# Six query tiles ahead of the memory tiles, first loads in quarters, memory squares one place later

**Profile.** How to read it: one execution, slowest core, us unless ns; L and a number is a source line. 1 busy time by engine, 2 the same in 40 slices (tenths; PEclk the granted TensorE clock), 3 DMA queues, 4 the chain that set the end, 5 groups by cost and what they waited for, 6 DMA issues and landing times.

```text
span 626.1 us, 13144 instructions; the slowest of 8 cores (621.9 to 626.1 us)
## 1 busy us (share of the span) xinstructions
PE 604.8 (97%) x4726; PEld 594.0 (95%) x4726; DVE 330.3 (53%) x660; ACT 191.2 (31%) x318; POOL 110.4 (18%) x116
## 2 busy tenths in 40 slices
PE   6999999999999999999999999999999999989995
PEld 6999989999999999899999989999998999979995
DVE  2668657565243267576446656643574554553112
ACT  1458522252323124122312412231252242311012
POOL 0000002021011113034111313311131430220002
PEclk9999899999999999999999999999999999989998
DMA  8999625964324334354433435443343633849991
GB/s 225 333 332 304 200 59 177 270 230 127 93 94 153 119 127 127 107 174 143 132 122 127 128 126 160 140 145 113 118 145 109 185 119 119 239 156 297 301 295 68
DMA packets 28735, 105.42 MB, mean 168 GB/s; under 512 B 3680, under 2 KB 5504, under 8 KB 28032
## 3 DMA queue, kind: packets, MB, share of 16 engines
q1 hardware_dynamic: 28384, 104.06, 52.8%
q10 hardware_dynamic: 288, 0.52, 0.4%
HBM read 99.72 MB, written 4.85 MB: 167 GB/s over the span
## 4 chain that ended last, share of the span: by engine, by line
PE 84%; DVE 6%; issue 4%; ACT 3%; DMA 2%; POOLq 0%; DVEq 0%; SPq 0%; ACTq 0%
PE xp L1189 33%; PE ob L1171 29%; PE xp L1171 5%; PE m L1224 4%; PE m L1217 2%; PE ob L1144 2%; PE m L1301 2%; DVE room L869 1%; DMA h_t<-x_own 1%; PE ob L1147 1%; DMA raw<-w_head 1%; DVE kv_room L1001 1%; PE xp L1144 1%; DVE kv_room L997 1%; PE xp L1204 1%
## 5 line engine op out<-in xcount | busy, mean ns | idle before, releaser
L1171 PE MATMUL ob<-u_own,raw 128*128 128x129 f32 (+1 forms) x1376 | 170.9, 278 | 4.0 <-DVE u_own L741 4.0
L1171 PEld LDWEIGHTS ob<-u_own,raw 128*128 128x128 f32 x1376 | 163.5, 193 | 7.4 <-issue 7.3
L693 POOL TENSOR_TENSOR row_lo<-raw,row_hi 128x256 fp32r<-128x256 f32 x80 | 73.3, 917 | 392.3 <-ACT row_hi L540 392.1
L1189 PE MATMUL xp<-u_hi,row_hi 128*128 128x344 f32 x480 | 108.3, 334 | 0.0
L1189 PE MATMUL xp<-u_hi,row_lo 128*128 128x344 f32 x480 | 101.6, 320 | 0.0
L1189 PE MATMUL xp<-u_lo,row_hi 128*128 128x344 f32 x480 | 101.5, 320 | 0.0
L540 ACT ACTIVATE row_hi<-raw 128x256 fp32r<-128x256 f32 x80 | 33.2, 415 | 212.3 <-PE xp L1189 207.5
L869 DVE SCALAR_TENSOR_TENSOR room<-room,par_sb 128x1028 f32<-128x1028 f32 x60 | 81.3, 1355 | 15.6 <-ACT room L560 11.4
L1189 PEld LDWEIGHTS xp<-u_lo,row_hi 128*128 128x128 f32 x480 | 80.7, 188 | 0.0
L1189 PEld LDWEIGHTS xp<-u_hi,row_lo 128*128 128x128 f32 x480 | 80.3, 188 | 0.0
L1189 PEld LDWEIGHTS xp<-u_hi,row_hi 128*128 128x128 f32 x480 | 77.2, 189 | 0.0
(11 more groups left out here) (266 smaller groups left out, 666.6 us busy)
## 6 DMA issues: line engine op xcount, KB each, us to landing
raw<-w_main SPq DMA_DIRECT2D x80, 640.0 KB, 4.7
raw<-w_out SPq DMA_DIRECT2D x44, 512.0 KB, 5.2
raw<-w_head SPq DMA_DIRECT2D x23, 512.0 KB, 10.6
x_row_sb<-x_row SPq DMA_DIRECT2D x4, 896.0 KB, 14.0
kv_room<-cs_rows SPq DMA_DIRECT2D x4, 512.0 KB, 6.5
kv_room<-mem SPq DMA_DIRECT2D x1, 1024.0 KB, 14.2
own<-keys SPq DMA_DIRECT2D x1, 1024.0 KB, 6.8
own<-vals SPq DMA_DIRECT2D x1, 1024.0 KB, 11.1
```

Source lines behind the costliest of these rows:

```text
L693: pool.tensor_tensor(row_lo[r][:], raw[t % RAW_SLOTS][:, KT * P:], row_hi[r][:].bitcast(F32), ALU.subtract).then_inc(row_low, 1)
L1171: mm = pe.matmul(bank(t)[:, 0:n], raw[t % RAW_SLOTS][:, k * P:(k + 1) * P], v, start=k == 0 and first_out(t), stop=k == KT - 1 and last_ou ...
L1189: mm = pe.matmul(xp[:, p, 0:PIECE], wt, u[:, k, p * PIECE:(p + 1) * PIECE], start=k == 0 and n == 0, stop=k == KT - 1 and n == 2)
```

**Old kernel.**

- time, median of 3 runs: 629.3 us (628.8 to 638.13)
- the profiled execution: its own time: 627.67 us
- its span, slowest core: 626.1 us (cores 621.9 to 626.1 us)
- granted TensorE clock, mean by core: 0.985 to 0.997
- PE busy: 604.8 us (97%)
- DVE busy: 330.3 us (53%)
- ACT busy: 191.2 us (31%)
- HBM read, written: 99.72 MB, 4.85 MB
- waits of PE from 0 to 85 us: for own columns 4.0, for the first operand 1.5, for the memory sums 1.1, for the row sums 0.5 us
- waits of PE from 85 us on: in the scan's products 6.7, in the last norm 0.7 us

**Task.**

```python
def mixer_layer(x, mk, mv, ...):
    u = rmsnorm(x, norm_w)
    proj = u @ w_in            # 1024 -> 4*1024 + 2048 + 3072 + 32 + 2*1024 + 3*1024 columns
    cb, cc, ch, cz, sz, sxbc, sdt, mq, mz, gr = jnp.split(proj, idx, axis=-1)
    y_a = (silu(cz) * cb * conv3(cc * ch)) @ w_a_out
    xs, bm, cm = split(silu(conv4(sxbc)))
    y, h_new = ssd_scan(xs, softplus(sdt + dt_bias), -exp(a_log), bm, cm, h0)
    y_s = gated_rmsnorm(y + d_skip * xs, sz, ssm_norm_w) @ w_s_out
    y_m = (silu(mz) * mem_attention(mq, mk, mv)) @ w_m_out
    g = sigmoid(gr)
    return x + (g[0] * y_a + g[1] * y_s + g[2] * y_m) @ w_o

mk, mv = split(rmsnorm(mem, mem_norm_w) @ w_mem_kv)   # 256 memory tokens
```

**Change tried.** Two query tiles leave the head and stand first in the main stage, where they find own columns that are already scaled, so their result is copied rather than multiplied; the gate tiles that they push out of the main stage's 80 steps go into the last stage. The own columns and the first weight tile are loaded in four parts each instead of two. The norm weights of the own columns (8 of 200 parameters) are loaded alone and first, the other parameters after the third weight tile, and the memory after the fourth weight tile instead of the fifth. ScalarE squares the memory after converting the first memory tile instead of before it. VectorE splits a memory tile before the sums over the memory squares rather than after, and TensorE's product with ones moves into the second memory tile, between its high and low products. GpSimd copies the own columns only after the own norm is done.

```diff
--- before.py
+++ after.py
@@ -53,6 +53,7 @@
 LOG1P_TERMS = 9
 WARM_UP = 8
 Y_CUT = 5
+PARTS = 4
 
 O_CB, O_CC, O_CH, O_CZ, O_SZ = 0, D, 2 * D, 3 * D, 4 * D
 O_XBC = O_SZ + INNER
@@ -71,9 +72,10 @@
 N_MAIN = PER_X * (NX - 1)
 
 
-EARLY_TILES = [("q", i) for i in range(KT)]
+N_EARLY = 6
+EARLY_TILES = [("q", i) for i in range(N_EARLY)]
 KV_TILES = [("k", i) for i in range(KT)] + [("v", i) for i in range(KT)]
-OWN_TILES = ([("mz", i) for i in range(KT)] + [("z", i) for i in range(ZT)]
+OWN_TILES = ([("q", i) for i in range(N_EARLY, KT)] + [("mz", i) for i in range(KT)] + [("z", i) for i in range(ZT)]
              + [(n, i) for i in range(KT) for n in ("ch", "cc", "cb", "cz")] + [("g", i) for i in range(3 * KT)])
 for place, i in ((9, 0), (10, 1), (25, 2), (26, 3)):
     OWN_TILES.insert(place, ("c", i))
@@ -353,12 +355,13 @@
 
 
         w_loaded = [sem(f"w_loaded{r}") for r in range(RAW_SLOTS)]
-        w_first = sem("w_first")
+        w_first = [sem(f"w_first{i}") for i in range(PARTS - 1)]
         own_done, part_done = sem("own_done"), sem("part_done")
         vec_read, act_read = sem("vec_read"), sem("act_read")
         row_high, row_low, kv_high = (sem(n) for n in ("row_high", "row_low", "kv_high"))
         kv_low = sem("kv_low")
-        own_in = [sem(f"own_in{i}") for i in range(2)]
+        own_in = [sem(f"own_in{i}") for i in range(PARTS)]
+        norm_in = sem("norm_in")
         mem_in, small_in, par_in, ones_in, consts_in = (sem(n) for n in ("mem_in", "small_in", "par_in", "ones_in", "consts_in"))
         row_in = [sem(f"row_in{i}") for i in range(4)]
         row_own = sem("row_own")
@@ -437,7 +440,7 @@
 
             return kv_low, t - T_KV + 1
 
-        halves = [slice(h * KT // 2, (h + 1) * KT // 2) for h in range(2)]
+        parts = [slice(h * KT // PARTS, (h + 1) * KT // PARTS) for h in range(PARTS)]
         columns = lambda ks: slice(ks.start * P, ks.stop * P)
         block = ctx.enter_context(nc.Block())
 
@@ -455,27 +458,29 @@
                         sp.wait_ge(row_low, old - T_MAIN + 1)
                 sp.dma_start(raw[r][:, 0:width(t)], tile_src(t)).then_inc(w_loaded[r], 16)
 
-            sp.dma_start(par[:], par_d).then_inc(par_in, 16)
-            for h in range(2):
-                sp.dma_start(x_own[:, halves[h], :], x_own_d[:, halves[h], :]).then_inc(own_in[h], 16)
+            sp.dma_start(par[:, C_NW:C_NW + KT], par_d[:, C_NW:C_NW + KT]).then_inc(norm_in, 16)
+            for h in range(PARTS):
+                sp.dma_start(x_own[:, parts[h], :], x_own_d[:, parts[h], :]).then_inc(own_in[h], 16)
             load(1)
             sp.dma_start(ones, consts_d[:, 0:P]).then_inc(ones_in, 16)
-            for t in range(2, 5):
-                load(t)
+            load(2)
+            sp.dma_start(par[:, 0:C_NW], par_d[:, 0:C_NW]).then_inc(par_in, 16)
+            sp.dma_start(par[:, C_NW + KT:], par_d[:, C_NW + KT:]).then_inc(par_in, 16)
+            load(3)
             sp.dma_start(keys_t, mem_d).then_inc(mem_in, 16)
-            for t in range(5, 10):
+            for t in range(4, 8):
                 load(t)
             sp.dma_start(consts[:, P:], consts_d[:, P:]).then_inc(consts_in, 16)
             sp.dma_start(w_dt[:], w_dt_d).then_inc(dt_in, 16)
             for i in range(4):
                 sp.dma_start(x_row[:, 2 * i:2 * i + 2, 0:PRE], x_row_d[:, 2 * i:2 * i + 2, :]).then_inc(row_in[i], 16)
-                load(2 * i + 10)
-                load(2 * i + 11)
+                load(2 * i + 8)
+                load(2 * i + 9)
             sp.dma_start(heads_sb[:], heads_d).then_inc(small_in, 16)
             sp.dma_start(valid[:], valid_d).then_inc(small_in, 16)
             sp.dma_start(hist_s[:], hist_s_d).then_inc(small_in, 16)
             sp.dma_start(hist_a[:], hist_a_d).then_inc(small_in, 16)
-            for t in range(18, NT):
+            for t in range(16, NT):
                 load(t)
                 s = t - RAW_SLOTS - T_MAIN
                 if s == 2:
@@ -568,27 +573,28 @@
                 act.activation(xc(n), cv[:, 4 + PRE:], ACT.Silu).then_inc(xc_ready, 1)
 
 
-            act.dma_start(raw[0][:, columns(halves[0])], w_head_d[0][:, columns(halves[0])]).then_inc(w_first, 16)
-            act.dma_start(raw[0][:, columns(halves[1])], w_head_d[0][:, columns(halves[1])]).then_inc(w_loaded[0], 16)
+            for h in range(PARTS):
+                act.dma_start(raw[0][:, columns(parts[h])], w_head_d[0][:, columns(parts[h])]).then_inc((*w_first, w_loaded[0])[h], 16)
             act.wait_ge(eps_set, 1)
             act.activation(small[:, 60:61], eps[:], ACT.Square).then_inc(table_in, 1)
-            for h in range(2):
+            for h in range(PARTS):
                 act.wait_ge(own_in[h], 16)
             act.activation(own_sq, x_own, ACT.Square).then_inc(own_squared, 1)
             act.wait_ge(own_summed, 1)
             act.activation(rs_own, m0[:, 0:W], ACT.Sqrt, scale=1.0 / D, bias=eps[:]).then_inc(own_root, 1)
-            act.wait_ge(par_in, 16)
+            act.wait_ge(par_in, 32)
             act.wait_ge(mem_in, 16)
             for k in range(KT):
                 act.activation(mem_hl[:, k, 0, :], keys_t[:, k, :], ACT.Copy, scale=pc_of(C_MN, k)).then_inc(mem_high, 1)
-            act.wait_ge(own_added, 1)
-            act.activation(mem_sq, keys_t, ACT.Square).then_inc(mem_squared, 1)
 
             for u in range(NT + 1):
                 s, t = u - T_MAIN, u - 1
                 kind, i = TILES[t] if t >= 0 else ("", 0)
                 if is_kv(u + 1):
                     high_kv(u + 1)
+                if u == T_KV - 1:
+                    act.wait_ge(own_added, 1)
+                    act.activation(mem_sq, keys_t, ACT.Square).then_inc(mem_squared, 1)
                 if 0 <= s + 2 < N_MAIN:
                     high_row(s + 2)
                 if t >= 0 and by_scalar(t):
@@ -681,7 +687,8 @@
 
         @block.gpsimd
         def _(pool):
-            for i in range(2):
+            pool.wait_ge(own_rs, 1)
+            for i in range(PARTS):
                 pool.wait_ge(own_in[i], 16)
             pool.tensor_copy(x_row[:, :, PRE:], x_own).then_inc(row_own, 1)
             for u in range(NT + 1):
@@ -733,12 +740,12 @@
 
             dve.memset(pc[:], 0.0).then_inc(warm_set, 1)
             dve.memset(eps[:], EPS).then_inc(eps_set, 1)
-            dve.wait_ge(par_in, 16)
-            dve.wait_ge(own_in[0], 16)
+            dve.wait_ge(norm_in, 16)
             for k in range(KT):
-                if k == KT // 2:
-                    dve.wait_ge(own_in[1], 16)
+                if k * PARTS % KT == 0:
+                    dve.wait_ge(own_in[k * PARTS // KT], 16)
                 dve.tensor_scalar(u_own[:, k, :], x_own[:, k, :], pc_of(C_NW, k), None, ALU.mult).then_inc(own_weighed[k // 4], 1)
+            dve.wait_ge(par_in, 32)
             dve.wait_ge(own_squared, 1)
             did(dve.tensor_tensor(own_sq[:, 0:4, :], own_sq[:, 0:4, :], own_sq[:, 4:8, :], ALU.add))
             settled()
@@ -788,7 +795,7 @@
                         dve.wait_ge(v_turned, i - 1)
                     read(dve.tensor_tensor(keys_t[:, i, :] if kind == "k" else v_turn[:, i % 2, :], bank(t)[:, 0:NM], rs_mem, ALU.mult))
                 elif kind == "q":
-                    read(dve.tensor_tensor(q[:, i, 0:CW], out, rs_own[:, 4:HW], ALU.mult))
+                    read(dve.tensor_tensor(q[:, i, 0:CW], out, rs_own[:, 4:HW], ALU.mult) if t < T_MAIN else dve.tensor_copy(q[:, i, 0:CW], out))
                 elif kind == "g":
                     if i == 0:
                         dve.wait_ge(sam_valued, 1)
@@ -1046,6 +1053,8 @@
             for u in range(NT + 1):
                 s, t = u - T_MAIN, u - 1
                 settled()
+                if is_kv(u + 1):
+                    low_kv(u + 1)
                 if u == T_KV:
 
                     dve.wait_ge(mem_squared, 1)
@@ -1054,8 +1063,6 @@
                     did(dve.tensor_tensor(mem_sq[:, 0:2, :], mem_sq[:, 0:2, :], mem_sq[:, 2:4, :], ALU.add))
                     settled()
                     dve.tensor_tensor(n_even[:, W:W + NM], mem_sq[:, 0, :], mem_sq[:, 1, :], ALU.add).then_inc(mem_added, 1)
-                if is_kv(u + 1):
-                    low_kv(u + 1)
                 if u == AT_MEM_SUM + 1:
                     dve.wait_ge(mem_root, 1)
                     dve.reciprocal(rs_mem, rs_mem).then_inc(mem_rs, 1)
@@ -1142,6 +1149,10 @@
                 for k in range(KT):
                     for v in range(2):
                         pe.matmul(out, chunk(kv_hi[r], k), mem_hl[:, k, v, :], start=k == 0 and v == 0, stop=False)
+                if t == T_KV + 1:
+                    pe.wait_ge(mem_added, 1)
+                    pe.wait_ge(own_root, 1)
+                    pe.matmul(m0[:, 0:NM], ones, n_even[:, W:W + NM], start=True, stop=True).then_inc(mem_summed, 1)
                 pe.wait_ge(*low_of(t))
                 for k in range(KT):
```

(12 more changed lines are left out.)

**After the run.**

| | before | after |
|---|---|---|
| time, median of 5 executions | 628.8 us | 633.57 us |
| profiled execution: its own time, span of the slowest core | 627.67, 626.1 us | 633.57, 632.0 us |
| spans of all cores | 621.9 to 626.1 us | 626.7 to 632.0 us |

The account below looks back on a forecast made before the run. TensorE was taken to bound the kernel, its head fed by transfers: 0.5 us lost ahead of the memory tiles plus 0.7 us at the sums, less some 0.5 us absorbed later, gives 0.7 us more: 630.0 us, range 627.2 to 632.6 us.

Parts of the forecast that it names:

- So the time moves only by TensorE's idle time at the head: Whole kernel: TensorE's work stays the same, so only its idle time at the head counts, 0.7 us more.
- Transfers feed the head: Head: two 512 KB tiles fewer at 351 GB/s bring TensorE's memory tiles 3.0 us earlier, near 24.6 instead of 27.64 us.
- The memory squares behind the first tile: Head, between the first two memory tiles' conversions: 1.90 us of squares; TensorE waits 1.8 us for the sums, against 1.10.
- The size of the head's loss: Head: some 0.5 us ahead of the memory tiles, another 0.7 us at the memory sums; 0.7 us more in sum.
- Later small waits: After the memory sums: small waits, such as the one for the row sum, can take in some 0.5 us of the loss.
- The way to a clearly slower time: After the memory-tile wait: TensorE at lower clock, plus longer last-scan-group wait, about 634 us; chance of over 2% slower 0.02.

Follow-up runs that it names:

- the last five runs: Kernel before, query tiles moved, z14/z15 behind convolution: 1.0045; changed kernel, eight head query tiles: 1.0017; unaltered: 1.0051; z14/z15 behind convolution: 1.0030; query behind `mz` too: 1.0019.
- the run with the order of tiles restored: Changed kernel with gate tiles z14 and z15 put behind the 32 convolution tiles, on the later chip: ratio 1.0030 (1.0019 to 1.0042) to the kernel before.

**Why the prediction was wrong.**

The prediction was 630.0 us (627.2 to 632.6 us), by an idle time in the head that grows by 0.7 us. Measured are 633.57 us and a ratio of 1.0083 (1.0054 to 1.0112).

**The step that failed: "So the time moves only by TensorE's idle time at the head", since TensorE's work stays the same.** The work did stay the same, and the main stage still grew, from 434.7 us to 436.6 us on six cores and 438.4 us on two, measured from the first to the last group of row products. This is the main cause of the slowdown: on one chip the changed kernel had a ratio of 1.0051, and with the two query tiles and two others put elsewhere in the main stage, which took these microseconds out again, 1.0019. Moving the two query tiles and nothing else brought a main stage of 436.9 us and more; all other edits without the move left it at 434.7 to 434.9 us on seven of eight cores. The longer main stage has two parts, both made by where the two query tiles were put.

- *VectorE's finish of a `cc` tile, 2.5 us of work on one of the short convolution's products, fell on the step in which it also copies a finished row tile (a projection tile for the whole sequence).* The short-convolution tiles come in groups of four and so do the steps of a row tile; two tiles ahead of them shift one period against the other. TensorE then stood 0.3 to 0.35 us at the start of four of the eight row tiles concerned. With two other tiles moved behind the convolution tiles, so that the groups stood as before, the main stage was 435.1 us on five of eight cores, and on one chip the ratio fell from 1.0051 (1.0036 to 1.0066) to 1.0030 (1.0019 to 1.0042). Copying the row tile first in VectorE's program did not help: the kernel was 2% slower than the one before the change, since the `cc` work then held up the row tile's convolution taps.
- *VectorE read the two query tiles in the first steps, where ScalarE had read the `mz` tiles.* Its low parts of the row operand (the whole sequence's columns, split for the row products) came about 1.1 us later. TensorE's fourth group of row products needs the last of them and came 0.35 us later on every core. The 4 MB of keys and values behind them were issued later too (14.58 us against 13.52 us after the first row product), and on two cores of eight, the held cores, a weight tile came so late that TensorE waited 1.4 us. With the query tiles behind the `mz` tiles as well, all eight cores had their 434.7 to 434.8 us again, and the ratio was 1.0019 (1.0006 to 1.0031). For the 0.35 us this is shown; for the held cores it is likely, but with eight query tiles in the head and the keys issued at 13.52 us one core of eight was held as well, so the late tile does not hang on the keys alone.

The time is that of the slowest core, and that was one of the two held cores: it began the main stage at 90.05 us, 1.6 us behind the median, and lost 3.7 us in it.

**Transfers feed the head: right, the size only in part.** A start of the memory tiles near 24.6 us was forecast, 3.0 us earlier than on the slowest core before. The median of the cores was 24.63 us, with 23.2 to 26.6 us across the cores, but the medians moved by 2.67 us, and the slowest core's start by 1.46 us, from 27.64 to 26.18 us; that 24.6 us was met so closely is luck. The own columns' quarters landed one after the other, the first used at 4.8 us and the last at 11.5 us on the slowest core, so the first tile began earlier and won nothing at its end.

**The memory squares behind the first tile: right.** A wait of 1.8 us for the memory sums was forecast, 1.62 us was measured.

**The size of the head's loss: too small.** The first row product came 1.85 us earlier for 3.6 us of work taken out, a loss of 1.7 us by the medians, not 0.7 us; on the slowest core it came 0.36 us earlier, a loss of 3.2 us. Later small waits did not take in any of it: the one for the row sum grew from 0.48 to 0.85 us. With the two tiles moved and nothing else the head lost only 0.5 us, and with the head's other edits alone (first loads in quarters, parameters later, memory earlier, squares later) the ratio was 1.0017 (1.0006 to 1.0029). One wait was not foreseen: the other parameters, moved behind the third weight tile, landed so late that VectorE idled 3.68 us ahead of the sum over the own squares, and TensorE 1.04 us behind it. The parameters now go in three transfers whose runs are 32, 576 and 192 bytes (8, 144 and 48 values of four bytes), and the page counts 4032 packets under 512 bytes where it counted 3680. The Trainium skill, page "DMA: Bandwidth & Descriptors", section "Specifications", gives 512 bytes as the least transfer for the full rate. No run here shows this by itself: between 5 and 10 us the slowest core moved 207 GB/s where the slowest core before had 266 GB/s, but another core of the changed kernel moved 296 GB/s, and the quarters were new as well.

**The way to a clearly slower time: not what happened.** The prediction's strongest way to about 634 us was a stretch of TensorE at its lower clock behind the longer wait ahead of the memory tiles, with a longer wait in the last scan group. The granted clock was 1.00 on all eight cores from 25 to 35 us, and TensorE's longest wait in the scan's products was 2.9 us before and after. That 634 us is near the 633.57 us measured is luck.

**What stays open.** The remaining ratio of 1.0019, about 1.2 us, is that of the head's edits together with a last stage longer by two tiles, on a chip that grants less clock there; no run parts the two. The changed kernel had a ratio of 1.0083 in its first measurement and 1.0051 on the later chip, with a main stage of 436.6 us on most cores in both; no run shows where that difference comes from. Nor is it shown why the `cc` tiles cost time at only four of eight row tiles.

**What to carry to other kernels.**

Moving equal work between stages of a full engine need not be neutral: before doing so, write down, for each step, what the other engines do in it, and see whether a periodic piece of theirs now falls on another period's deadline. A reader that waited 1.8 us for the bottleneck engine is slack of that size; 2.5 us of work put ahead of it turned the wait round at half of the places. And where a stage's head is fed by transfers, work taken out of it comes back only as fast as the transfers do.

**What the hardware showed beyond that.**

On the two chips of the last five runs TensorE was granted 0.81 to 0.98 of its full clock in most stretches of 10 us between 560 and 610 us, in the last stage, where it was busy for 10.00 of 10 us with own tiles. On the chip of the first profiles the same stretches read 1.00 on the slowest cores. In the main stage of these five runs, just as busy with row products between the own tiles, it read 1.00 on nearly all cores; in the run with the order of tiles restored two cores read 0.81 to 0.83 between 275 and 290 us and lost some 2 us by it. On the first of the two chips a last stage with the two tiles more took 6.2 us more (77.9 and 71.7 us, medians of the cores), on the chip of the first profiles 3.6 us.
